# A depthwise convolution on TensorE, with tokens dealt out over partitions

## Chip, cores and metric

One Trainium2 chip, eight cores. Each core runs the same program on one sequence of the batch, and no core waits for another. The metric is the device time of the slowest core in microseconds (us).

## What is computed

The reference has two layers. Each has a token mixer and a gated feed-forward part, both with RMS norms, and scale and shift from a conditioning vector. What matters here is branch B of the mixer, 384 channels wide:

```
h = a * sigmoid(g)                                 # a, g: two blocks of the input projection
h = causal_depthwise_conv(h, conv_w, conv_b)       # 31 taps per channel
y_b = silu(layer_norm(h, conv_norm_g, conv_norm_b))
y = concat([rms_norm(y_a), rms_norm(y_b), rms_norm(y_c)]) @ w_out
x = x + g1 * rms_norm(y)
# then: u = causal_depthwise_conv(rms_norm(x)... @ ffn_up, 3 taps); y = (gelu(ug) * uv) @ ffn_down; x = x + g2 * rms_norm(y)
```

The sequence has 4096 tokens, the model 1024 channels, the feed-forward part 2 x 2816.

## The kernel before

Channels lie on partitions and tokens on the free axis. A tile is T = 512 tokens. There are 8 tiles and 2 layers, so 16 units k, in the order of `ORDER`: two tiles through layer 0, the same two through layer 1, and so on. Three generators per engine make up a unit: `mixer(k)` in 45 stages, `ffn(k)` in 32 (22 "up" stages of 16 matmuls, an empty one, 8 "down" stages of 22 matmuls, an empty one), and `post(k)`. All engines step through them in one order that is written out by hand, the string `SLOT`: while `ffn(k)` runs (u), the stages of `mixer(k + 1)` (m) are placed between its stages, and those of `post(k - 1)` (p).

In `mixer` on TensorE, stages 8 to 10 make the three pairs of gate and value blocks (`B_GLU`, line 394), stage 11 two blocks for the pooling branch, stages 12 and 13 the V blocks (line 417). Stages 14 to 16 are the convolution: for each of three groups of 128 channels, 31 matmuls of 512 columns, one per tap, with a diagonal 128x128 matrix of that tap's weights, accumulate in one PSUM bank (line 429). Their right-hand side is `HC`, the gated product with 30 tokens of halo in front, shifted by one token per tap. The diagonals are built once by VectorE (`diagonals`), stored in HBM (`dg_b`) and loaded by SyncE in pieces of 7 or 8 matrices through the ring `WA` of RA = 4 buffers, which the input and output projections share. Stages 17 to 19 hold the U blocks. Beside them, lines 439 and 444 sum YM and its squares over channels for the layer norm; VectorE spreads mean and reciprocal deviation over a diagonal `D4`; two fp32 matmuls of 512 columns (lines 451 and 456) broadcast them to all partitions, and VectorE subtracts and multiplies (lines 935 and 947). Stages 20 to 22 are pooling and spatial gating (line 469), 24 to 26 the sums for the branch norms. Stages 28 to 35 are the output projection (line 492), which waits for `YT`, written by eight VectorE products (line 974) in stage 27.

ScalarE evicts the convolution (line 680), computes tanh and the affine part of the layer norm (lines 721 and 723) and the logarithm and exponential of the norms. VectorE does two products per half block of an up stage (lines 1029 and 1032), the last one frees the PSUM pair (line 1036). GpSimd multiplies the gated halves into `AT` (line 1239) and adds to the residual `X`. SyncE issues all loads of cast weights: `WU` (RU = 3) and `WD` (RD = 3) for the up and down matrices. For the first tile, GpSimd loads the fp32 weights with a cast and SyncE stores them as bf16 in HBM.

A bank or a buffer is reused after a counter of its consumer, for example:

```
for tap in range(lo, hi):
    mm = pe.matmul(out, lhsT=w[:, tap - lo, :], rhs=HC[:, c, tap:tap + T], start=tap == 0, stop=tap == 30)
mm.then_inc(p_dg, 1)
```

## Time and profile before

| | |
|---|---|
| median of 3 runs | 3806.52 us (3804.48 to 3807.66) |
| the profiled execution | 3799.4 us, span of its slowest core (2) 3797.9 us |
| spans of the eight cores | 3760.4 to 3797.9 us, mean granted TensorE clock 0.940 to 0.946 |
| busy share of the span | PE 85%, PEld 38%, DVE 57%, ACT 53%, POOL 27% |
| chain that ended last | PE 53%, DVE 15%, DMA 12%, issue 9%, ACT 8% |
| costliest groups | L544 1320.4 us, L558 644.2 us, L429 336.0 us of TensorE |
| DMA | 551.05 MB in 188693 packets, mean 145 GB/s |

PE is TensorE's matmuls, PEld its weight loads (they overlap), DVE VectorE, ACT ScalarE, POOL GpSimd, SP SyncE. A busy time is the union of the records of an engine or line; a mean is that of one record, and records of pipelined matmuls overlap. An idle time is given with what ended it. The granted clock is a share of 2.4 GHz.

### The profile page before, as it was taken

What the parts mean: (1) busy time and instruction counts of PE and PEld (TensorE: products, weight loads), DVE (VectorE), ACT (ScalarE), POOL (GpSimd) and SP (SyncE); (2) the same over time, 40 slices, a digit from 0 to 9 for tenths busy, and PEclk for the clock granted to TensorE, in tenths of its full rate; (3) what the DMA queues carried; (4) which work ended last, traced back from release to release, by engine and by line L of the source; (5) the groups of instructions that cost most, each with busy time, mean ns of one, the idle gap of its engine ahead of it and who ended that gap; (6) DMA issues with size and microseconds to landing.
All of it is one profiled execution on the core that took longest, in us unless ns stands there. A gap on an engine that the chain in (4) does not pass through costs nothing.

```text
span 3797.9 us, 54792 instructions; the slowest of 8 cores (3760.4 to 3797.9 us)
## 1 busy us (share of the span) xinstructions
PE 3226.8 (85%) x15368; PEld 1443.7 (38%) x15368; DVE 2164.1 (57%) x3597; ACT 2019.1 (53%) x3459; POOL 1027.5 (27%) x786
## 2 busy tenths in 40 slices
PE   2568876888798899989989898988989899989997
PEld 1323323434334343434434343443434344444443
DVE  2444553565365665656566665656566565656574
ACT  1253543554456555465555655565565556556553
POOL 1222241242232323223222323222232322222142
PEclk8778888998999999999999999999999999999998
DMA  8879667576654444434344453433344453333343
GB/s 184 198 169 190 183 149 179 127 169 178 159 178 138 139 162 121 138 111 130 111 159 149 144 166 116 141 108 120 118 146 164 146 168 120 130 113 117 117 134 112
DMA packets 188693, 551.05 MB, mean 145 GB/s; under 512 B 21488, under 2 KB 29168, under 8 KB 182256
## 3 DMA queue, kind: packets, MB, share of 16 engines
q1 hardware_dynamic: 167824, 476.07, 39.1%
q0 software_dynamic: 20576, 71.48, 11.9%
q8 instruction: 134, 2.20, 0.2%
q14 instruction: 159, 1.30, 0.1%
HBM read 549.92 MB, written 69.01 MB: 163 GB/s over the span
## 4 chain that ended last, share of the span: by engine, by line
PE 53%; DVE 15%; DMA 12%; issue 9%; ACT 8%; POOL 1%; SPq 1%; DVEq 0%; ACTq 0%; POOLq 0%
PE PU L544 17%; PE PU L558 12%; PE PM L429 8%; PE PM L394 6%; PE PM L492 5%; DVE ACC L1029 5%; DVE YF L1049 3%; ACT VN L700 3%; DVE ACC L1032 2%; PE PM L417 2%; DVE YM L860 2%; PE SM L386 2%; DMA down_b<-WD 1%; DMA WA<-dg_b 1%; DMA up_b<-WU 1%
## 5 line engine op out<-in xcount | busy, mean ns | idle before, releaser
L544 PE MATMUL PU<-HTF,WU 128*128 128x512 bf16 x5632 | 1320.4, 393 | 158.5 <-DVE ZT L1036 122.5
L544 PEld LDWEIGHTS PU<-HTF,WU 128*128 128x128 bf16 x5632 | 556.2, 100 | 888.5 <-issue 301.2
L1239 POOL TENSOR_TENSOR AT<-ACC 128x512 bf16<-128x512 f32 x352 | 452.3, 1285 | 1414.1 <-ACT ACC L801 1413.6
L1029 DVE SCALAR_TENSOR_TENSOR ACC<-PU,PV,ACC 128x511 f32<-128x511 f32 x704 | 524.8, 745 | 448.0 <-ACT ACC L796 437.0
L796 ACT ACTIVATE ACC<-PU,PV 128x512 f32<-128x512 f32 x704 | 536.0, 773 | 397.9 <-PE PU L544 387.6
L558 PE MATMUL PU<-AT,WD 128*128 128x512 bf16 x2816 | 644.2, 386 | 39.3 <-DMA WD<-down_c 35.5
L1032 DVE SCALAR_TENSOR_TENSOR ACC<-PU,PV,ACC 128x510 f32<-128x510 f32 x704 | 526.6, 748 | 75.0 <-DVE ACC L1029 1.8
L558 PEld LDWEIGHTS PU<-AT,WD 128*128 128x128 bf16 x2816 | 277.0, 99 | 382.9 <-issue 72.2
L394 PE MATMUL PM<-HTM,WA 128*128 128x512 bf16 x1408 | 354.1, 403 | 54.2 <-ACT HTM L632 28.2
L429 PE MATMUL PM<-HC,WA 128*128 128x512 bf16 x1488 | 336.0, 383 | 34.0 <-DMA WA<-dg_b 34.0
L985 DVE SCALAR_TENSOR_TENSOR YM<-YM,DV,SSM 128x512 f32<-128x512 f32 x128 | 183.2, 1500 | 317.7 <-ACT SSM L613 317.7
L1223 POOL TENSOR_TENSOR X<-X,YM 128x512 f32<-128x512 f32 x128 | 206.5, 1646 | 370.7 <-DVE YM L985 370.7
L1253 POOL TENSOR_TENSOR X<-X,YF 128x512 f32<-128x512 f32 x128 | 199.5, 1588 | 338.8 <-DVE YF L1049 338.8
L492 PE MATMUL PM<-HTM,WA 128*128 128x512 bf16 x1024 | 240.2, 383 | 20.9 <-DMA WA<-w_out_c 9.9
L801 ACT ACTIVATE ACC<-ACC 128x512 f32<-128x512 f32 x352 | 218.9, 622 | 69.5 <-DVE ACC L1038 68.8
L394 PEld LDWEIGHTS PM<-HTM,WA 128*128 128x128 bf16 x1408 | 140.6, 102 | 252.3 <-issue 117.5
L429 PEld LDWEIGHTS PM<-HC,WA 128*128 128x128 bf16 x1488 | 145.2, 98 | 214.1 <-issue 43.5
L1049 DVE SCALAR_TENSOR_TENSOR YF<-YF,DV,SSF 128x512 f32<-128x512 f32 x128 | 154.2, 1264 | 122.7 <-ACT SSF L818 122.7
L809 ACT ACTIVATE SQF<-PU 128x512 bf16<-128x512 f32 x128 | 75.9, 593 | 273.8 <-PE PU L558 264.1
L997 DVE TENSOR_TENSOR ACC<-X,SSM 128x512 f32<-128x512 f32 x128 | 78.5, 684 | 224.2 <-ACT SSM L613 224.2
L386 PE MATMUL SM<-SQM,onesb 128*128 128x512 bf16 x432 | 149.5, 392 | 49.7 <-ACT SQM L605 44.0
L605 ACT ACTIVATE SQM<-YM 128x512 bf16<-128x512 f32 x240 | 137.4, 618 | 63.8 <-PE SM L386 34.9
(131 smaller groups left out, 2766.6 us busy)
## 6 DMA issues: line engine op xcount, KB each, us to landing
WU<-up_b SPq DMA_DIRECT2D x308, 512.0 KB, 3.4
WD<-down_b SPq DMA_DIRECT2D x224, 352.0 KB, 3.0
WA<-w_in_b SPq DMA_DIRECT2D x154, 256.0 KB, 2.8
WA<-dg_b SPq DMA_DIRECT2D x144, 256.0 KB, 3.0
WA<-w_out_b SPq DMA_DIRECT2D x112, 256.0 KB, 2.7
YF<-mod_c POOLq DMA_DIRECT2D x24, 1024.0 KB, 15.8
WU<-up_c POOLq DMA_DIRECT2D x44, 512.0 KB, 7.6
up_b<-WU SPq DMA_DIRECT2D x44, 512.0 KB, 6.5
```

The lines of the kernel that those rows point to most:

```text
L386: pe.matmul(out, lhsT=onesb[:], rhs=SQM[:, i % 4, :], start=c == 0, stop=c == n - 1).then_inc(p_sqm, 1)
L394: mm = pe.matmul(out, lhsT=w[:, kc, :], rhs=HTM[:, kc, :], start=kc == 0, stop=kc == 7)
L429: mm = pe.matmul(out, lhsT=w[:, tap - lo, :], rhs=HC[:, c, tap:tap + T], start=tap == 0, stop=tap == 30)
L492: mm = pe.matmul(out, lhsT=w[:, kc, :], rhs=YT[:, kc, :], start=kc == 0, stop=kc == 7)
L544: mm = pe.matmul(PU[:, pair, g, :], lhsT=WU[:, i % RU, kc, g * 128:(g + 1) * 128], rhs=HTF[:, kc, :], start=kc == 0, stop=kc == 7)
L558: mm = pe.matmul(PU[:, pair, m % 2, :], lhsT=WD[:, i % RD, kc, :], rhs=AT[:, 11 * half + kc, :], start=half == 0 and kc == 0, stop=half == ...
L796: act.activation(out=ACC[:, n % 3, g, :], in_=PU[:, pair, g, :], func=AF.Identity, scale=PV[:, l, PV_FW + 88 + jj:PV_FW + 89 + jj], bias=P ...
L801: act.activation(out=ACC[:, n % 3, 0, :], in_=ACC[:, n % 3, 0, :], func=AF.Gelu).then_inc(a_gl, 1)
L1029: n = step(v.scalar_tensor_tensor(out=acc[:, g, 1:T], in0=PU[:, pair, g, 0:T - 1], scalar=fw(1, jj), in1=acc[:, g, 1:T], op0=ALU.mult, op1 ...
L1032: n = step(v.scalar_tensor_tensor(out=acc[:, g, 2:T], in0=PU[:, pair, g, 0:T - 2], scalar=fw(0, jj), in1=acc[:, g, 2:T], op0=ALU.mult, op1 ...
L1049: v.scalar_tensor_tensor(out=YF[:, m, :], in0=YF[:, m, :], scalar=DV[:, l, 24 + m:25 + m], in1=SSF[:], op0=ALU.mult, op1=ALU.mult).then_in ...
L1239: g.tensor_tensor(out=AT[:, j - 1, :], in0=acc[:, 0, :], in1=acc[:, 1, :], op=ALU.mult).then_inc(g_at, 1)
```

## The change

Within a tile, token 4q + r goes to position q of phase r. `HR` holds 12 groups of 32 channels; partition 32r + i holds phase r of channel i of the group, 128 positions and a halo of 8. One 128x128 matrix then mixes four phases of 32 channels: for each of 9 shifts `sh` it holds the taps of lags 4 sh + s - r, and 9 matmuls of 128 columns per group replace 31 of 512 per 128 channels: 108 per unit instead of 93.

VectorE writes the gated product in the order of phases into `HP` (it shares memory with `UU`), and 16 DMAs on SyncE, each of 32 partitions and 3 x 128 bf16 elements per partition, move it to `HR`. Bias, layer norm and tanh work in the new layout: ScalarE's bias additions become 12 of 128 columns each, the statistics use the matrices `SEL` and `blkb`, the broadcasts are 128 columns wide, VectorE's subtraction becomes one instruction and its multiplication 12. The norm scale moves from ScalarE to VectorE. After the branch norm, 12 VectorE products write `HR` again, 16 DMAs bring it back to `YB`, and three copies on GpSimd put the tokens in order in `YT`. `mixer` gets two more stages ahead of the output projection, and `SLOT` is rewritten. The pieces of `dg_b` are 9 matrices, 288 KB. The diff, cut:

```diff
-DGP = [(0, 8), (8, 16), (16, 24), (24, 31)]
+
+
+NG, NS, HALO, Q = 12, 9, 8, T // 4
...
-p p u m u m p u m u m u m u u u m m u u m u m m m p m u u m m u m u u
-u u m u m m m m m u m u m u m m u m m u u m m m m m m m m m m m u m u
-m u m u m m u m m u u
+p p u m u p m u m u m u m m m u u m u m m m p m u u u m m u u m u u m
+u m u m m m u u m u m m u u m m u m u m m m u u m m m m m m m m m m m
+u m u m u m m m u m m u u
 """
-NM, NF, NP = 45, 32, 4
+NM, NF, NP = 47, 32, 4
...
+    HP = UU.bitcast(BF16)[:, 0:3 * T].rearrange("p (c r q) -> p c r q", c=3, r=4)
+    YB = HP
+
+    HRG = HR[:].rearrange("p (c b) q -> p b c q", b=4)
+
     U3 = UU[:, 0:1024].rearrange("p (c t) -> p c t", c=2)
...
+            def sum_phases(k, out, c0, c1):
+                for c in range(c0, c1):
+                    i = Q_N * k + Q_BR + 2 + c
+                    pe.wait_ge(a_sqm, i + 1)
+                    for j in range(4):
+                        mm = pe.matmul(out[:, 0:Q], lhsT=blkb[:], rhs=SQM[:, i % 4, j * Q:(j + 1) * Q], start=c == 0 and j == 0, stop=c == 2 and j == 3)
+                    mm.then_inc(p_sqm, 1)
...
                     out = bank_free(k, B_CONV + c)
-                    pe.wait_ge(mb[bank(k, B_GLU + 2 * c + 1)[0]], bank(k, B_GLU + 2 * c + 1)[1] + 1)
+                    pe.wait_ge(d_hr, 256 * (k + 1))
                     pe.wait_ge(a_halo, 4 * k + 1)
-                    for q in range(4):
-                        lo, hi = DGP[q]
-                        w = a_landed(k, A_DG + 4 * c + q)
-                        for tap in range(lo, hi):
-                            mm = pe.matmul(out, lhsT=w[:, tap - lo, :], rhs=HC[:, c, tap:tap + T], start=tap == 0, stop=tap == 30)
+                    for j in range(4):
+                        w = a_landed(k, A_DG + 4 * c + j)
+                        for sh in range(NS):
+                            mm = pe.matmul(out[:, j * Q:(j + 1) * Q], lhsT=w[:, sh, :], rhs=HR[:, 4 * c + j, HALO - sh:HALO - sh + Q],
+                                           start=sh == 0, stop=sh == NS - 1)
...
                 out = bank_free(k, B_BM)
-                pe.wait_ge(v_d4, 2 * k + 1)
...
                 in_block(k, A_U + 2, B_U2)
                 yield
...
+                pe.wait_ge(v_me, k + 1)
+                pe.matmul(out[:, 0:Q], lhsT=ME[:, 1].rearrange("p s h -> p (s h)"), rhs=identf[:], start=True, stop=True).then_inc(p_bc, 1)
                 for c in range(2):
...
+                sum_phases(k, out, 0, 2)
+                yield
+                sum_phases(k, out, 2, 3)
                 sm_free(k, U_BRA)
...
-                pe.wait_ge(v_yt, 8 * k + 8)
+                yield
+                yield
+                pe.wait_ge(v_yt, 5 * k + 5)
+                pe.wait_ge(g_yb, 3 * k + 3)
                 for m in range(8):
...
-                    act.activation(out=YM[:, 3 + c, :], in_=PM[:, b, :], func=AF.Identity, bias=PV[:, l, PV_CB + c:PV_CB + c + 1]).then_inc(mb[b], 1)
+                    for j in range(4):
+                        i = act.activation(out=YM[:, 3 + c, j * Q:(j + 1) * Q], in_=PM[:, b, j * Q:(j + 1) * Q], func=AF.Identity,
+                                           bias=PV[:, l, PV_CB + 4 * c + j:PV_CB + 4 * c + j + 1])
...
-                    i = 6 * k + 3 + c
+
+                def norm_bias(c):
                     if c < 2:
                         act.wait_ge(v_ct, 2 * k + c + 1)
                     else:
                         act.wait_ge(mb[bank(k, B_BR)[0]], bank(k, B_BR)[1] + 1)
-                    if c == 0:
-                        act.wait_ge(mb[bank(k, B_GLU + 3)[0]], bank(k, B_GLU + 3)[1] + 1)
-                    elif c == 1:
-                        act.wait_ge(mb[bank(k, B_GLU + 5)[0]], bank(k, B_GLU + 5)[1] + 1)
+                    for j in range(4):
+                        z = YM[:, 3 + c, j * Q:(j + 1) * Q]
+                        i = act.activation(out=z, in_=z, func=AF.Identity, bias=PV[:, l, PV_CNB + 4 * c + j:PV_CNB + 4 * c + j + 1])
+                    i.then_inc(a_si, 1)
+
...
-                    act.activation(out=TH[:, i % 2, :], in_=YM[:, 3 + c, :], func=AF.Tanh, scale=DV[:, l, 32 + c:33 + c],
-                                   bias=DV[:, l, 35 + c:36 + c]).then_inc(a_si, 1)
-                    act.activation(out=YM[:, 3 + c, :], in_=YM[:, 3 + c, :], func=AF.Identity, scale=PV[:, l, PV_CNG + c:PV_CNG + c + 1],
-                                   bias=PV[:, l, PV_CNB + c:PV_CNB + c + 1]).then_inc(a_si, 1)
+                    act.wait_ge(a_si, done)
+                    act.activation(out=TH[:, (6 * k + 3 + c) % 2, :], in_=YM[:, 3 + c, :], func=AF.Tanh, scale=0.5).then_inc(a_si, 1)
+
+                norm_bias(0)
+                norm_bias(1)
+                half_tanh(0, 6 * k + 1)
+                norm_bias(2)
+                half_tanh(1, 6 * k + 2)
+                half_tanh(2, 6 * k + 4)
...
+                    v.wait_ge(g_yb, 3 * k)
                 for c in range(3):
...
-                                           op0=ALU.add, op1=ALU.mult).then_inc(mb[ba], 1)
+                    v.scalar_tensor_tensor(out=HP[:, c].rearrange("p r q -> p q r"), in0=TH[:, (6 * k + c) % 2, :].rearrange("p (q r) -> p q r", r=4),
+                                           scalar=1.0, in1=PM[:, ba, :].rearrange("p (q r) -> p q r", r=4), op0=ALU.add, op1=ALU.mult).then_inc(mb[ba], 1)
                     yield
                 yield
...
                 bm = bank(k, B_BM)[0]
                 br_ = bank(k, B_BR)[0]
                 v.wait_ge(p_bc, 2 * k + 1)
+                yb = YM[:, 3:6, :].rearrange("p c (j q) -> p (c j) q", j=4)
+                v.tensor_tensor(out=yb, in0=yb, in1=PM[:, bm, 0:Q].unsqueeze(1).broadcast_to([128, NG, Q]), op=ALU.subtract).then_inc(mb[bm], 1)
+                v.wait_ge(g_crs, k + 1)
+                v.tensor_copy(out=ME[:, 1], in_=S4[:, 3, :].unsqueeze(2).broadcast_to([128, 4, 32])).then_inc(v_me, 1)
+                yield
+                v.wait_ge(p_bc, 2 * k + 2)
+                v.wait_ge(mb[bm], bank(k, B_BM)[1] + 1)
                 for c in range(3):
...
-                    else:
-                        v.wait_ge(mb[bm], bank(k, B_BM)[1] + 1)
-                    i = v.tensor_tensor(out=YM[:, 3 + c, :], in0=YM[:, 3 + c, :], in1=PM[:, br_, :], op=ALU.mult)
+                    for j in range(4):
+                        z = yb[:, 4 * c + j, :]
+                        i = v.scalar_tensor_tensor(out=z, in0=z, scalar=PV[:, l, PV_CNG + 4 * c + j:PV_CNG + 4 * c + j + 1], in1=PM[:, br_, 0:Q],
+                                                   op0=ALU.mult, op1=ALU.mult)
...
-                for br in range(3):
+
+                i = R_N * k + R_BR + 1
+                v.wait_ge(a_rs, i + 1)
+                v.wait_ge(a_halo, 4 * k + 4)
+                for j in range(NG):
+                    h = v.scalar_tensor_tensor(out=HR[:, j, HALO:HALO + Q], in0=yb[:, j, :], scalar=PV[:, l, PV_BRC + j:PV_BRC + j + 1], in1=SSM[:, i % 3, 0:Q],
+                                               op0=ALU.mult, op1=ALU.mult)
+                h.then_inc(v_yp, 1)
+                for br in (0, 2):
                     i = R_N * k + R_BR + br
                     v.wait_ge(a_rs, i + 1)
                     for c in BRANCH[br]:
                         v.scalar_tensor_tensor(out=YT[:, c, :], in0=YM[:, c, :], scalar=PV[:, l, PV_BR + c:PV_BR + c + 1], in1=SSM[:, i % 3, :],
                                                op0=ALU.mult, op1=ALU.mult).then_inc(v_yt, 1)
...
+            def conv_blocks(i):
+                l, h = divmod(i, 4)
                 if i >= 2:
                     v.wait_ge(d_dgst[i - 2], 16)
-                v.tensor_tensor(out=DGS[:, i % 2], in0=identh[:].unsqueeze(1).broadcast_to([128, 31, 128]),
-                                in1=PV[:, l, PV_CW + 31 * c:PV_CW + 31 * c + 31].unsqueeze(2).broadcast_to([128, 31, 128]),
+                v.tensor_tensor(out=DGS[:, i % 2].rearrange("p k (s h) -> p k s h", s=4),
+                                in0=identh[:].rearrange("p (s h) -> p s h", s=4).unsqueeze(1).broadcast_to([128, 27, 4, 32]),
+                                in1=WT4[:, l, 27 * h:27 * h + 27, :].unsqueeze(3).broadcast_to([128, 27, 4, 32]),
                                 op=ALU.mult).then_inc(v_dg, 1)
...
-                for _ in range(8):
-                    yield
+                for _ in range(9):
+                    yield
+
+                g.wait_ge(d_yb, 256 * (k + 1))
+                for c in range(3):
+                    g.tensor_copy(out=YT[:, 3 + c, :].rearrange("p (q r) -> p q r", r=4), in_=YB[:, c].rearrange("p r q -> p q r")).then_inc(g_yb, 1)
...
+                sp.wait_ge(mb[bank(k, B_GLU + 5)[0]], bank(k, B_GLU + 5)[1] + 1)
+                for r in range(4):
+                    for b in range(4):
+                        sp.dma_start(out=HRG[32 * r:32 * r + 32, b, :, HALO:HALO + Q], in_=HP[32 * b:32 * b + 32, :, r, :]).then_inc(d_hr, 16)
...
+                sp.wait_ge(v_yp, k + 1)
+                for r in range(4):
+                    for b in range(4):
+                        sp.dma_start(out=YB[32 * b:32 * b + 32, :, r, :], in_=HRG[32 * r:32 * r + 32, b, :, HALO:HALO + Q]).then_inc(d_yb, 16)
+                yield
+                yield
                 for m in range(8):
...
+def _taps(w):
+    out = np.zeros((4, 32, NG, NS, 4), np.float32)
+    for r in range(4):
+        for sh in range(NS):
+            for s in range(4):
+                lag = 4 * sh + s - r
+                if 0 <= lag <= 30:
+                    out[r, :, :, sh, s] = w[30 - lag].reshape(NG, 32).T
+    return out.reshape(128, NG * NS * 4)
+
```

## Rows read from the trace of the kernel before

**Rows 1.** Windows of one period: start:end, length, busy PE PEld DVE ACT POOL, clock, DMA, GB/s.

```profile
2784.00:2838.00 54.00, 43.91 (x199) 18.91 (x198) 45.91 (x76) 37.21 (x56) 23.85 (x17) 1.00 0.39 127
2838.00:2902.00 64.00, 64.00 (x306) 29.63 (x304) 37.05 (x71) 27.05 (x45) 14.34 (x9) 1.00 0.57 184
2902.00:2938.00 36.00, 27.96 (x145) 13.04 (x143) 26.14 (x47) 26.62 (x56) 6.96 (x5) 0.86 0.40 139
2938.00:2999.00 61.00, 58.33 (x267) 25.81 (x266) 22.47 (x30) 34.95 (x61) 14.16 (x9) 1.00 0.48 143
sum 215.00, PE 194.20 PEld 87.40 DVE 131.57 ACT 125.83 POOL 59.31; mean PE 48.55 PEld 21.85 DVE 32.89 ACT 31.46 POOL 14.83
```

**Rows 2.** Groups by line and form: busy us, mean ns | idle before, releaser.

```profile
L544 PE MATMUL PU<-HTF,WU 128*128 128x512 bf16 x5632 | 1320.4, 393 | 158.5 <-DVE ZT L1036 122.5 <-DMA WU<-up_c 23.9 <-DMA WU<-up_b 7.7
...
L429 PE MATMUL PM<-HC,WA 128*128 128x512 bf16 x1488 | 336.0, 383 | 34.0 <-DMA WA<-dg_b 34.0
...
L429 PEld LDWEIGHTS PM<-HC,WA 128*128 128x128 bf16 x1488 | 145.2, 98 | 214.1 <-issue 43.5
...
L680 ACT ACTIVATE YM<-PM,PV 128x512 f32<-128x512 f32 x48 | 33.0, 687 | 237.4 <-PE PM L429 237.4
...
L723 ACT ACTIVATE YM<-YM,PV 128x512 f32<-128x512 f32 x48 | 38.9, 809 | 0.0
...
L700 ACT ACTIVATE VN<-YM,VST 128x64 bf16<-128x64 f32 x384 | 130.4, 435 | 0.0
...
L1239 POOL TENSOR_TENSOR AT<-ACC 128x512 bf16<-128x512 f32 x352 | 452.3, 1285 | 1414.1 <-ACT ACC L801 1413.6
```

**Rows 3.** Timeline of PE: start us, length us, line, count.

```profile
2848.67 2.76 PE L417 MATMUL PM<-WV,HTM 128*128 128x384 bf16 x16
...
2860.78 6.87 PE L429 MATMUL PM<-HC,WA 128*128 128x512 bf16 x31
...
2906.09 0.46 PE L444 MATMUL SM<-onesb,SQM 128*128 128x1 bf16 x12
...
2909.78 1.10 PE L451 MATMUL PM<-D,onesf 128*128 128x512 f32 x2
...
2920.80 4.62 PE L544 MATMUL PU<-HTF,WU 128*128 128x512 bf16 x16
```

**Rows 4.** Timeline of DVE, in the first up blocks.

```profile
3000.39 4.76 DVE L1049 SCALAR_TENSOR_TENSOR YF<-YF,DV,SSF 128x512 f32<-128x512 f32 x4 [4.97 <-ACT SSF L818]
...
3005.07 0.74 DVE L1029 SCALAR_TENSOR_TENSOR ACC<-PU,PV,ACC 128x511 f32<-128x511 f32 x1
...
3008.39 0.75 DVE L1029 SCALAR_TENSOR_TENSOR ACC<-PU,PV,ACC 128x511 f32<-128x511 f32 x1
...
3038.86 4.90 DVE L860 TENSOR_TENSOR YM<-YM,SSM 128x512 f32<-128x512 f32 x8
```

**Rows 5.** Timelines of PE and DVE around the output projection.

```profile
2938.18 9.66 PE L558 MATMUL PU<-AT,WD 128*128 128x512 bf16 x44
...
2948.29 5.34 PE L492 MATMUL PM<-HTM,WA 128*128 128x512 bf16 x24 [0.45 <-DVE HTM L974]
...
2942.44 5.39 DVE L974 SCALAR_TENSOR_TENSOR HTM<-YM,PV,SSM 128x512 bf16<-128x512 f32 x8 [4.23 <-ACT SSM L754]
```

**Rows 6.** Timeline of SP's first issues; DMA issues (count, KB, us to landing).

```profile
3.46 0.43 SPq L1448 DMA_DIRECT2D IC<-ic  x1
...
3.94 1.02 SPq L1449 DMA_DIRECT2D INVW<-invw  x1
...
5.63 20.98 SPq L1454 DMA_DIRECT2D SQF<-sgub  x12
...
WA<-dg_b SPq DMA_DIRECT2D x144, 256.0 KB, 3.0
```

**Rows 7.** Timeline of DVE: the same instruction of periods 4 and 16.

```profile
1038.67 0.20 DVE L1007 TENSOR_TENSOR CORR<-ZT,PV 128x44 f32<-128x44 f32 x1
...
3643.49 0.20 DVE L1007 TENSOR_TENSOR CORR<-ZT,PV 128x44 f32<-128x44 f32 x1
```

165 lines of the change are left out of this document (87 added, 78 removed).

## The prediction

> **What bounds the kernel now.** I read the windows of one period first. From the first slots of the channel-mixer part of unit k to the same point of unit k+1 is 215.0 us, and TensorE is busy 194.2 us of it; VectorE has 131.6, ScalarE 125.8 [rows 1]. The reader is to see that the four stretches differ. In the first (54 us; call it A: first up blocks, norms) TensorE has 43.9 and VectorE 45.9: VectorE sets the pace. In the second (B, 64 us; input projection, convolution) TensorE is busy all 64.0 and VectorE 37. In the third (C, 36 us; U blocks, norm statistics, gating) nobody is full: TensorE 28, VectorE 26, ScalarE 27, at a granted clock of 0.86; chains of small steps set it. In the fourth (D, 61 us; down and output projections) TensorE has 58.3.
>
> The groups by line say where VectorE holds TensorE: of the idle time before the up matmuls 122.5 us is the wait for VectorE's release of the PSUM pair [rows 2]. The timelines of single engines then give pace and order [rows 3 to 6]. Twelve periods run from 1038.67 to 3643.49, so 217.1 us each [rows 7]; the first three are longer, held by cast weight loads.
>
> **Step 1, the convolution matmuls.** Removed: 93 of 512 columns per unit. 31 of them take 6.87 us, less the drain of the last, which makes 0.2165 us each (16 of 384 columns take 2.76 us, 0.1625 each) [rows 3]: 20.1 us. Added: 9 x 12 = 108 of 128 columns. The trace has no such stream. From 512 and 384 columns the pace is columns/2.4 GHz plus about 3 ns, so 0.056 us. Bound below: 12 one-column matmuls, each with 128 columns of weights, take 0.46 us, 0.027 each, so the weight load doesn't hold the pace under that and 0.053 us of columns is the floor. Bound above: the weight load's own record, 0.098 us [rows 2, 3]. I take 0.056, since the one-column row shows loads overlapping: 6.0 us, so **-14.1 us** (with 0.098: -9.5). The Trainium skill's page "TensorE: Matmul & The Clock Gate", section "Back-to-back issue gap", states about 81 ns per matmul for a sustained N=128 stream with weight loads. By it the step would be 20.1 - 8.7 = -11.4 us. No run here shows such a stream.
>
> **Step 2, the two fp32 broadcasts** shrink from 512 to 128 columns. One takes 1.10 us for its two passes [rows 3]; three quarters of the part that grows with columns, about 0.65 us each, goes: -1.3 us in C, beside chains.
>
> **Step 3, the slots.** The written-out order is changed too. Before, 11 up blocks stood until the first gate block had passed and 8 during B; after, 8 and 8, and 6 instead of 3 in C. In A an up block costs VectorE 3.32 us (3005.07 to 3008.39) [rows 4]. Work there: 11 x 3.32 + 9.5 for the YF products + 4.9 for L860 = 50.9 of the window's 54 us [rows 1]; after, 8 x 3.32 + 14.4 = 41.0. With between none and all of the 3.1 us of waits kept, A falls by 10 to 13 us: **-11**. B is the sum of TensorE's work, so step 1 comes off whole: 64 to 50 us, while VectorE needs 8 x 3.32 + 12 = 38 us: covered. If the cover were thinner by 11 us, VectorE would be next.
>
> C gains three up blocks, 3 x 16 x 0.2165 = 10.4 us of TensorE and 10 us of VectorE, and has 8 us of TensorE idle to put them in [rows 1]. But VectorE (26 + 10) and ScalarE come close to full: ScalarE evicts the convolution in 12 pieces for 3, and adds 12 bias pieces for 3 whole-row ones. A 512-column eviction is 0.69 us, a 64-column one 0.34 [rows 2]; 128 columns I put at 0.37. That is 24 x 0.37 = 8.9 against 3 x 0.69 + 3 x 0.81 = 4.5 us (0.81: the whole-row one that it replaces) [rows 2], +4.4, of which most lies in C. The third up block there waits for the PSUM pair. I put C at 36 + 10.4 - 3.3 (idle filled) - 1.3 + 2 = 43.8, **+8** (bounds: +2, all idle filled; +12, nothing filled and ScalarE's share on the path).
>
> **Step 4, the relayout forward.** SyncE issues 16 DMAs after the last gated product. Back-to-back issues at the start stand 0.48 us apart (3.46 to 3.94) [rows 6]; 16 are 7.7 us, and a load lands 3.0 us after its issue [rows 6]: 10.7 us. TensorE has in the meantime the V blocks (2 x 2.6) and three up blocks (10.4), 15.6 us. Hidden, 4.9 us to spare. Behind it on SyncE stand the up-weight loads; the first is needed after the V blocks and the first convolution block, with three buffers ahead: hidden too. Without this cover it would cost 10.7.
>
> **Step 5, the relayout back.** This one is on the path. Before, VectorE starts its eight branch products 4.3 us after D's first matmul, and the output projection starts at 2948.29, 10.1 us after it, with two down blocks as cover and 0.45 us of wait [rows 5]. After: VectorE and ScalarE leave C later, because three up blocks stand there, and lag by one more up block (3.3): the products start about 7.6 us after D's start; 12 products of 128 columns: eight of 512 take 5.39 us, 0.66 each, so between 2.0 (columns only) and 7.9 (as many as instructions), nearer the lower: 3.2; 16 issues 7.7; landing 3.0; three bf16 copies on GpSimd, whose 512-column product of two operands is 1.29 us [rows 2]; one operand, so 0.5 to 1.3 each, say 0.9: 2.7. Sum 24.2 us. Cover: three down blocks, 14.4 us, plus about 2 us that the first waits for the last AT product. So TensorE waits 7 us. SyncE holds the sixth down piece behind these 16 issues, until about 21 us; it falls into the same wait. The output part then starts 14.1 us later, one down block (4.8) has moved ahead of it, and a gap of this length gives a stretch of half clock: 16 up matmuls at 1.2 GHz part of the way took 4.62 instead of 3.6 us [rows 3]: +1. D: 14.1 - 4.8 + 1 = **+10**. Bounds: +3 (issues of 0.32 us, copies of 0.5, products of 2.0 us, start not late), +20 (products 7.9, late start, copies 1.3, half clock longer).
>
> **Sum.** -11 - 14 + 8 + 10 = -7 a period; one microsecond back (0 to 4) for the denser weight traffic of B (12 x 288 KB instead of 3 MB, plus small packets, in 50 instead of 64 us at a DMA share of 0.57 [rows 1]): -6. Twelve periods: -72. The three early periods I leave at zero, as the cast loads hold them. Start: the first mixer runs alone, both relayouts bare (10.7 + 14), its convolution 14 shorter, and a fourth block of weights has to be built and stored ahead of it; I put the start at +8, between +11 for the relayouts alone and, if the cast loads cover them, nothing. Total **-64 us**. The profiled execution took 3799.4 us (span 3797.9); less 64 is 3735. The median of the runs is 0.19% above it: **3742 us**.
>
> **Rivals.**
> (a) *The up blocks fill C and the path back costs little* (the start not late, short issues). C +4, D +4: -16 a period, 3806.5 - 184 = 3622. For it: C has 8 us idle, and nothing else needs SyncE. Against: 16 issues alone are half of D's cover. Its nearer half (3650 to 3690) is likelier than its end.
> (b) *A small matmul is held by its weight load.* At 0.098 us, B's gain is 4.6 less: -1.4 a period, about 3797, on the edge of no change. For it: the load's record is longer than the 0.053 us of columns. Against: the one-column row. By the 81 ns of the Trainium skill's page "TensorE: Matmul & The Clock Gate" it would be 2.7 less, -3.3 a period, 3774.
> (c) *Slower: SyncE's issues.* INVW's issue at the start takes 1.02 us, and the 12 of SQF behind it 1.75 each, with the queues full [rows 6]. At 1.07 a DMA the way back costs 9.4 more and the way there passes its cover by 4: -6 + 13.4 = +7.4 a period, about 3806.5 + 97 = 3903; at 1.75 some 4170. It decides where the way back costs 5.3 us more (64 over 12 periods), 0.33 per issue, so from 0.81 us an issue. For it: each DMA is cut into 96 strips of 256 bytes, and they pile up behind weight loads. Against: DMA share is 0.40 to 0.57, not 1.
> That the change doesn't do what it says is no case: the pieces, buffers and matmuls are all in the diff.
>
> **Numbers.** Forecast 0.42, (a) 0.22, (b) 0.14, (c) 0.22. What this measurement can tell from no change is 0.2%, 7.6 us. Faster: nearly all of the forecast and (a), half of (b): 0.69. Same: half of (b), a rest of the forecast: 0.07. Slower 0.24, (c) and the forecast's upper edge. Of the forecast's own range, with C and D at their bounds, 3680 to 3800. The range of 8 in 10 reaches into (a) and (c): 3645 to 3865.
>
> **What would show it.** Convolution groups of 36 matmuls in 2.1 us (wrong: 3 us and more); no idle before the first of them; TensorE idle before the first output block about 7 us, released by GpSimd's copies; issues on SyncE some 0.5 us apart in runs of 16; the up blocks in A fewer at the same VectorE pace; C at about 44 us. The prediction is wrong if the issues stand apart by more than 0.81 us, or if that wait is under 2 or over 13 us.

## The result and the profile after

The changed kernel takes **3954.9 us** (median, 3947.7 the lowest); the kernel before, run beside it, 3807.1. The ratio is **1.0375**, 95% interval 1.0341 to 1.0408: slower by 3.75%, where 3742 us and "faster" were forecast, and outside the range of 3645 to 3865. Some runs were disturbed (one die of four cores at a lower clock): ratios and comparisons leave them out, and where the profiled execution was such a run (e2, e13), the cores of the other die are read.

The profiled execution took 3954.3 us (span 3952.8). Its 16 periods, by the same instruction as in [rows 7]:

```profile
1099.22 0.20 DVE L1062 TENSOR_TENSOR CORR<-ZT,PV 128x44 f32<-128x44 f32 x1
...
3797.01 0.20 DVE L1062 TENSOR_TENSOR CORR<-ZT,PV 128x44 f32<-128x44 f32 x1
```

Twelve periods of 224.8 us, against 217.1: **+7.7 each, +92 in all**. The part ahead of them (start and three early periods) ends at 1099.2 instead of 1038.7: **+60**. The tail has 155.8 against 154.4. These are the slowest cores; on the mean of all eight the period goes from 216.6 to 224.6 and the early part from 1024.9 to 1089.7. Between the cores of one run the early part differs by up to 42 us (before) and the period by up to 2, so that a small difference between two slowest cores says nothing unless the means agree.

One period in the windows that answer to [rows 1], same columns, A, B, C and D from the top:

```profile
3131.80:3175.20 43.40, 35.52 (x151) 15.09 (x154) 36.50 (x57) 31.46 (x47) 20.03 (x14) 0.96 0.39 131
3175.20:3231.40 56.20, 50.31 (x312) 26.04 (x315) 38.48 (x67) 27.93 (x53) 14.27 (x9) 1.00 0.67 220
3231.40:3284.20 52.80, 40.22 (x201) 18.48 (x204) 40.45 (x78) 33.85 (x77) 9.90 (x8) 0.87 0.39 131
3284.20:3356.80 72.60, 59.99 (x258) 26.09 (x264) 23.46 (x37) 33.39 (x59) 17.19 (x12) 0.93 0.37 109
```

| stretch | before | forecast | after |
|---|---|---|---|
| A | 54 | 43 | 43.4 |
| B | 64 | 50 | 56.2 |
| C | 36 | 44 | 52.8 |
| D | 61 | 71 | 72.6 |

TensorE's busy time fell from 194.2 to 186.0 us a period: the matmuls got cheap. The period got longer because TensorE now stands idle in B, C and D (5.9, 12.6 and 12.6 us; before 0, 8.0 and 2.7). The groups by line and form (busy us, mean ns | idle before, releaser):

```profile
L455 PE MATMUL PM<-HR,WA 128*128 128x128 bf16 x1728 | 119.4, 230 | 55.1 <-DMA HR<-PA 29.2 <-DMA WA<-dg_b 21.6 <-ACT YM L691 3.6
...
L918 DVE SCALAR_TENSOR_TENSOR PA<-TH,PM 128x512 bf16<-128x512 f32 x48 | 116.7, 2432 | 42.9 <-PE PM L421 41.3
...
L709 ACT ACTIVATE YM<-PM,PV 128x128 f32<-128x128 f32 x192 | 54.6, 366 | 73.1 <-PE PM L455 73.0
...
L1271 POOL COPY HTM<-PA 128x512 bf16<-128x512 bf16 x48 | 48.2, 1039 | 285.2 <-DMA PA<-HR 285.2
```

The convolution has 119.4 us against 336.0 [rows 2]. But the gated product (L918), which now writes two-byte elements 256 bytes apart so that the tokens lie dealt, takes 2.43 us; in the kernel before it took 0.69:

```profile
L868 DVE SCALAR_TENSOR_TENSOR HC<-TH,PM 128x512 bf16<-128x512 f32 x48 | 33.0, 688 | 82.2 <-PE PM L394 81.7
```

ScalarE's eviction of 128 columns (L709) takes 366 ns, as estimated. In TensorE's timeline (start, length, what it waited for in brackets) the places where it stands are these, from B to D:

```profile
3178.21 3.61 PE L421 MATMUL PM<-HTM,WA 128*128 128x512 bf16 x16 [1.13 <-DVE PA L918]
...
3183.81 3.61 PE L421 MATMUL PM<-HTM,WA 128*128 128x512 bf16 x16 [1.98 <-DVE PA L918]
...
3188.38 1.89 PE L421 MATMUL PM<-HTM,WA 128*128 128x512 bf16 x7 [0.96 <-DVE PA L918]
...
3206.37 2.18 PE L455 MATMUL PM<-HR,WA 128*128 128x128 bf16 x36 [0.54 <-DMA HR<-PA]
...
3244.82 0.56 PE L478 MATMUL PM<-identf_s,ME 128*128 128x128 f32 x2 [3.40 <-ACT ME L722]
3245.44 3.36 PE L421 MATMUL PM<-HTM,WA 128*128 128x512 bf16 x8
...
3253.30 0.58 PE L487 MATMUL PM<-DD,PWb 128*128 128x512 bf16 x1 [2.97 <-DVE YM L993]
3253.68 9.55 PE L574 MATMUL PU<-HTF,WU 128*128 128x512 bf16 x31
...
3274.83 5.30 PE L574 MATMUL PU<-HTF,WU 128*128 128x512 bf16 x16 [3.57 <-DVE ZT L1091]
...
3304.70 1.01 PE L588 MATMUL PU<-AT,WD 128*128 128x512 bf16 x2 [8.50 <-DMA WD<-down_b]
...
3309.78 5.41 PE L522 MATMUL PM<-HTM,WA 128*128 128x512 bf16 x24
```

B: 4.1 us of waits for the spread-out product, then the forward leg, almost hidden (0.54), and 0.86 us for the up weights queued behind it. C: three waits of 3.0 to 3.6 us, with matmuls in part at 1.2 instead of 2.4 GHz behind each (8 in 3.36 us instead of 1.89, 31 in 9.55 instead of 6.87, 16 in 5.30 instead of 3.61). D: 8.50 us of wait, but for a weight load and not for GpSimd's copies. D in the timelines of the other engines:

```profile
3286.89 2.69 SPq L1408 DMA_DIRECT2D WD<-down_b  x2
3287.63 3.24 DVE L1022 SCALAR_TENSOR_TENSOR HR<-YM,PV,SSM 128x128 bf16<-128x128 f32 x12 [4.59 <-ACT SSM L799]
...
3290.94 10.22 SPq L1467 DMA_DIRECT2D PA<-HR  x16
...
3301.39 8.67 SPq L1408 DMA_DIRECT2D WD<-down_b  x4
3302.56 3.02 POOL L1271 COPY HTM<-PA 128x512 bf16<-128x512 bf16 x3 [16.98 <-DMA PA<-HR]
```

Twelve products in 3.24 us, 16 issues in 10.22 (0.64 each), the copies done at 3305.58, 21.4 us after D's start at 3284.20. The third down piece's second half is queued behind the 16 issues on SyncE: it is issued at 3301.39 and TensorE goes on with it at 3304.70. It then has the rest of that piece to do before the output blocks, which start at 3309.78 without a wait: the copies had been done for 4.2 us. So in this kernel it is the late weights that set the start of the output blocks; with the weights in time the copies would (e5).

### The profile page after: what moved, and what is told of

It reads as the page before. It is cut to its first block, busy times and chain, and to the rows that moved or that the text cites. A ratio compares the mean times of both kernels' runs of the same rounds, so it can differ in the third digit from the quotient of the medians.

```text
span 3952.8 us, 56520 instructions; the slowest of 8 cores (3914.6 to 3952.8 us)
## 1 busy us (share of the span) xinstructions
PE 3060.1 (77%) x15472; PEld 1423.0 (36%) x15752; DVE 2271.0 (57%) x3837; ACT 2037.9 (52%) x3763; POOL 1068.4 (27%) x835
## 4 chain that ended last, share of the span: by engine, by line
PE 31%; DVE 26%; issue 12%; DMA 11%; ACT 9%; SPq 8%; POOL 2%; DVEq 0%; ACTq 0%; POOLq 0%; another core or an unknown queue 0%
PE PU L574 11%; PE PU L588 9%; DVE ACC L1084 7%; PE PM L522 5%; DVE ACC L1087 4%; SPq L1467 4%; DVE YF L1104 3%; SPq L1442 3%; ACT ACC L843 2%; DVE PA L918 2%; DVE YM L907 2%; PE PM L421 2%; ACT SQM L635 1%; PE SM L404 1%; DVE YM L993 1%
## 5 line engine op out<-in xcount | busy, mean ns | idle before, releaser
L574 PE MATMUL PU<-HTF,WU 128*128 128x512 bf16 x5484 | 1346.3, 402 | 187.6 <-DVE ZT L1091 146.0
L574 PEld LDWEIGHTS PU<-HTF,WU 128*128 128x128 bf16 x5632 | 568.0, 103 | 920.4 <-issue 360.7
L588 PE MATMUL PU<-AT,WD 128*128 128x512 bf16 x2738 | 660.8, 395 | 183.4 <-DMA WD<-down_b 112.4
L421 PE MATMUL PM<-HTM,WA 128*128 128x512 bf16 x1373 | 368.3, 410 | 98.5 <-DVE PA L918 44.2
L522 PE MATMUL PM<-HTM,WA 128*128 128x512 bf16 x1007 | 240.9, 385 | 35.5 <-POOL HTM L1271 29.4
L635 ACT ACTIVATE SQM<-X 128x512 bf16<-128x512 f32 x192 | 115.5, 627 | 96.0 <-POOL X L1282 82.4
L455 PE MATMUL PM<-HR,WA 128*128 128x128 bf16 x1728 | 119.4, 230 | 55.1 <-DMA HR<-PA 29.2
```

The lines of the kernel that those rows point to most:

```text
L421: mm = pe.matmul(out, lhsT=w[:, kc, :], rhs=HTM[:, kc, :], start=kc == 0, stop=kc == 7)
L522: mm = pe.matmul(out, lhsT=w[:, kc, :], rhs=YT[:, kc, :], start=kc == 0, stop=kc == 7)
L574: mm = pe.matmul(PU[:, pair, g, :], lhsT=WU[:, i % RU, kc, g * 128:(g + 1) * 128], rhs=HTF[:, kc, :], start=kc == 0, stop=kc == 7)
L588: mm = pe.matmul(PU[:, pair, m % 2, :], lhsT=WD[:, i % RD, kc, :], rhs=AT[:, 11 * half + kc, :], start=half == 0 and kc == 0, stop=half == ...
L635: act.activation(out=SQM[:, n % 4, :], in_=in_, func=AF.Square).then_inc(a_sqm, 1)
```

## The experiments

For each kernel the table gives the profiled execution, the end of the early part, the mean of the twelve periods, and the ratio to the kernel before with its interval, where there is one. For e2 and e13 the early part and the period are those of cores 7 and 5.

| kernel | us | early | period | ratio |
|---|---|---|---|---|
| before | 3799 | 1038.7 | 217.1 | 1 |
| after | 3954 | 1099.2 | 224.8 | 1.0375 |
| e1 read with a stride | 3912 | 1089.2 | 222.2 | 1.0290 (1.0255 to 1.0325) |
| e2 no way back | 3796 (median) | 1053.9 | 215.3 | 0.9969 (0.9953 to 0.9985) |
| e3 before, small matmuls | 3697 | 1040.9 | 208.1 | 0.9723 (0.9704 to 0.9742) |
| e4 before, new order | 3848 | 1036.2 | 221.1 | |
| e5 back on GpSimd | 3937 | 1091.1 | 224.0 | 1.0375 (1.0308 to 1.0443) |
| e6 old order | 4053 | 1108.5 | 231.8 | 1.0645 (1.0610 to 1.0681) |
| e7 nothing moved | 3735 | 1031.0 | 211.9 | 0.9826 (0.9776 to 0.9876) |
| e8 e1 + e5 + e6 | 3984 | 1097.1 | 227.6 | 1.0471 (1.0438 to 1.0504) |
| e9 e1 + shared and sooner | 3814 | 1079.0 | 214.6 | 1.0050 (1.0006 to 1.0094) |
| e10 e1 + e5 + fourth piece | 3858 | 1085.0 | 217.9 | |
| e11 e9 + fourth piece | 3864 | 1077.4 | 218.6 | 1.0156 (1.0101 to 1.0211) |
| e12 e3, no pooling adds | 3643 | 1030.7 | 204.8 | 0.9613 (0.9433 to 0.9794) |
| e13 e9, adds on GpSimd | 3823 (lowest) | 1063.2 | 215.8 | 1.0053 (1.0017 to 1.0088) |
| e14 before, adds on GpSimd | 3803 | 1043.0 | 216.9 | |
| e15 e9, copies on VectorE | 3816 | 1070.4 | 215.5 | 1.0048 (0.9984 to 1.0112) |
| e16 e13 + e15 | 3827 | 1075.6 | 216.0 | 1.0052 (1.0023 to 1.0081) |
| e17 e15, DD sooner | 3798 | 1066.5 | 214.4 | 0.9996 (0.9977 to 1.0015) |
| e18 before, DD sooner | 3807 | 1041.9 | 217.4 | 0.9989 (0.9971 to 1.0008) |

### e1: the stride moved from the write to the reads

```diff
-out=HP[:, c].rearrange("p r q -> p q r"), in0=TH[...].rearrange("p (q r) -> p q r", r=4)
+out=HP[:, c],                             in0=TH[...].rearrange("p (q r) -> p r q", r=4)   # in1 likewise
```

> The gated product is written in the order of phases with contiguous 2-byte elements, and the stride of four elements lies on its two fp32 inputs instead; same result. Theory 1: the scattered 2-byte write is what makes this product 2.43 us instead of 0.69, its 3 x 1.74 us a unit hold up VectorE and through it TensorE in B and C; with the stride on the read side it takes about 0.7 us, the waits of the input blocks on it go, a period falls by 4 to 6 us, in all 3955 - 70 = about 3885 us. Rival: a stride of four costs the same on whichever side, 2.4 us stay, 3955 us. Rival 2: it becomes short, but VectorE had room in B, and the time stays within 10 us of 3955.

```profile
L918 DVE SCALAR_TENSOR_TENSOR PA<-TH,PM 128x512 bf16<-128x512 f32 x48 | 51.3, 1069 | 55.7 <-PE PM L421 54.4
```

The product falls from 2.43 to 1.07 us and TensorE no longer waits for it. It is worth 2.6 us a period and 10 early (3.2 and 8 on the mean of the cores), 43 in all, less than the 70 expected. In B the 4.1 us of waits go, and those for the forward leg and the up weights shrink to 0.22 and 0.37; but in D the wait for the down weights grows from 8.50 to 9.95.

### e2: no way back

The conv products go straight into the output projection's operand, in dealt order; the 16 DMAs and the three copies are left out, so the projection mixes tokens.

```diff
-h = v.scalar_tensor_tensor(out=HR[:, j, HALO:HALO + Q], in0=yb[:, j, :], ...)
+h = v.scalar_tensor_tensor(out=YT[:, 3 + j // 4, (j % 4) * Q:(j % 4 + 1) * Q], in0=yb[:, j, :], ...)
```

> The relayout back is left out (16 DMAs, the three copies): VectorE's 12 products write YT themselves, in the order of phases, so the order of tokens in that branch isn't restored. Theory: the way back is the largest loss, the output blocks start about 11 us after D's start instead of 25, the wait for the down weights behind SyncE's issues goes, a period falls by 10 to 12 us: 3955 - 150 = about 3805. Rival: most of that delay is the late end of VectorE's and ScalarE's work in C, which stays: 3 to 4 us a period, about 3905.

3796 us, 9 below what was expected: the way back costs 9.5 us a period and 45 us early, 159 in all, more than the whole loss.

### e3 and e4: the two halves of the change that move nothing, each in the kernel before

e3 gives the kernel before nine matmuls of 128 columns for 31 of 512 (its convolution then computes something else) and keeps the order; e4 keeps the matmuls and takes the new order of slots.

```diff
-for tap in range(lo, hi):
-    mm = pe.matmul(out, lhsT=w[:, tap - lo, :], rhs=HC[:, c, tap:tap + T], ...)
+for sh in range(9):
+    mm = pe.matmul(out[:, 128 * q:128 * q + 128], lhsT=w[:, min(sh, hi - lo - 1), :], rhs=HC[:, c, ...128 columns], ...)
```

> The kernel before, in its old order of slots, in which the convolution is 36 matmuls of 128 columns per 128 channels instead of 31 of 512 (no relayout; what it convolves isn't the reference's). Theory: the matmuls run at 56 ns, 14 us a period come off TensorE's work, and as VectorE has 37 us of work in B for then 50 us of time, they come out whole: 3807 - 14 x 15 = about 3600. Rival: with the convolution gone short, VectorE is no longer caught up at the start of C, C grows, and only half comes out: about 3700.

> The kernel before with the changed kernel's order of slots (less its two extra mixer stages), convolution and layout as before. Theory: A loses 11 us of a period and C gains as much, as C's idle is made of chains that up blocks don't fill: within 20 us of 3807. Rival: the order itself is worse by what C grew in the changed kernel beyond the 8 us forecast: 3807 + 8 x 12 = about 3900. Rival 2: up blocks fill C's idle where VectorE isn't late: 3807 - 60 = about 3747.

e3 gains 9.0 us a period and not 14.1: B falls to 51.4 us, C rises to 40.1. e4 loses 4.0. In its period C has 50.2 us (from 2696.92 to the second row below), 13.6 more than before by the same two instructions (2901.61 to 2938.18), for three up blocks worth 10.4:

```profile
2736.36 6.44 PE L544 MATMUL PU<-HTF,WU 128*128 128x512 bf16 x16 [4.40 <-DVE ZT L1036]
...
2747.13 14.40 PE L558 MATMUL PU<-AT,WD 128*128 128x512 bf16 x66
```

The last up block of C waits 4.40 us for its PSUM pair and then takes 6.44 us where 16 such matmuls take 3.61 at full clock. The 8 us that TensorE had idle in C were not filled: they are 10.4 in e4.

### e5: the way back issued by GpSimd

```diff
-sp.wait_ge(v_yp, k + 1)      # and 16 x sp.dma_start(out=YB[...], in_=HRG[...])
+g.wait_ge(v_yp, k + 1)       # and 16 x g.dma_start(out=YB[...], in_=HRG[...])
```

> The changed kernel with the sixteen transfers of the way back issued by GpSimd, which holds only the copies behind them, and not by SyncE, whose down-weight loads are queued behind them. Theory 1 (SyncE's 10.2 us of issues hold up the down weights: TensorE waits 8.2 us in D for WD<-down_b): that wait falls under 2 us, part of it comes back as a wait for the copies themselves (they end at about the same time), so 3 to 6 us per period of 12 and about half of that in the three early ones: 3900 us, against 3955. Theory 2 (the way back itself, not the queue, sets D: issues, landing and copies end where they did): TensorE's wait moves to the copies with the same length, and the time stays within 10 us of 3955. If GpSimd issues at 1.0 us each or slower, the way back ends over 6 us later and the kernel is slower than 3955.

Theory 2 is the nearer: 3937 us, 18 below the changed kernel, with the same ratio. The weights now come in time, the period is 0.8 us shorter, and the wait goes over to the copies (GpSimd, then TensorE, in D):

```profile
3276.30 8.73 POOL L1271 DMA_DIRECT2D PA<-HR  x16 [5.87 <-DVE HR L1022]
...
3287.57 3.00 POOL L1276 COPY HTM<-PA 128x512 bf16<-128x512 bf16 x3 [2.54 <-DMA PA<-HR]
```

```profile
3290.93 7.02 PE L522 MATMUL PM<-HTM,WA 128*128 128x512 bf16 x24 [7.29 <-POOL HTM L1276]
```

This is the serial chain: 3.5 us from D's start (3269.01) to the first product, 3.2 products, 8.7 issues, 2.5 landing, 3.0 copies. The output blocks start 21.9 us after D's start, 3.7 sooner than in the changed kernel, and nearly half of that is lost again at once: their first 24 matmuls take 7.02 us here and 5.41 there.

### e6 and e8: the old order under the small matmuls

> The changed kernel with the places that the kernel before gives its up blocks and down pieces: three fewer up blocks ahead of the conv stage, two down pieces moved ahead of the output blocks. Theory 1 (the new order costs C what the order alone cost in the kernel before, +4 us per period: 221.1 against 217.1): 220 to 221 us per period against 224.8, 3905 to 3915 us. Theory 2 (the three up blocks ahead of the conv cover the forward leg, 16 issues in 10 to 14 us with the landing behind them): without them TensorE waits up to 10 us for the dealt halves ahead of the conv, and the time is 3955 to 4050 us.

> The changed kernel with three edits together: the gated product reads with a stride and writes in one run, the way back is issued by GpSimd, and the up blocks stand in the order of before. If the three savings add up (2.6 us per period and 12 us early for the first, 3 to 6 for the second, 4 for the third): 213 to 215 us per period, 3790 to 3830 us, level with the kernel before at 3807. If one of them only uncovers the next wait (the forward leg without its cover, or the copies of the way back): 3850 to 3900 us.

```profile
3288.79 3.61 PE L455 MATMUL PM<-HR,WA 128*128 128x128 bf16 x36 [3.35 <-DMA HR<-PA]
...
3377.59 4.41 PE L588 MATMUL PU<-AT,WD 128*128 128x512 bf16 x11 [9.05 <-DMA WD<-down_b]
...
3403.35 0.59 PE L404 MATMUL SM<-SQM,onesb 128*128 128x512 bf16 x1 [4.97 <-ACT SQM L635]
```

Both were misses: e6 is 99 us slower than the changed kernel, e8 73 us slower than e1. In e6 C shrinks to 37.6 us (3318.9 to 3356.5) and A grows to 57.9, which nearly cancels (-15.2 and +14.5); what is lost lies in B, 58.8 for 56.2, and D, 77.9 for 72.6. Ahead of the convolution TensorE waits 3.35 us for the dealt halves where it waited 0.54, and in D 4.97 us for norm statistics. So the new order is 4 us a period worse with the old convolution and 7 better in the changed kernel: its price can't be read from one half of a change. e8's three savings don't add up; the order outweighs the other two.

### e7: nothing moved

Neither leg; the tokens are not dealt (the convolution then mixes others), and the gated product writes straight to where the convolution reads, in four runs of 128.

> The changed kernel with neither leg of the relayout: the gated product is written in one run straight to where the conv reads it, and the conv's products straight to the output projection. It leaves out the dealing of tokens over partitions, so the conv mixes other tokens; the instructions of TensorE are those of the changed kernel. Against the run without the way back (3796 us) it drops the forward leg's 16 transfers and the spread-out 2-byte writes. Theory 1 (relayout hidden forward except for the spread-out writes, 2.6 us per period and 10 us early): 3755 us. Theory 2 (the forward leg also makes VectorE late at the start of C, through the packed order of its work): period at 208 us or less as in the small-matmul run, 3700 to 3720 us. Either way what is left over the 3699 us of the small matmuls alone is the new order and the smaller pieces of work.

```profile
2993.00:3043.20 50.20, 49.42 (x312) 26.35 (x316) 32.02 (x63) 27.72 (x53) 14.28 (x9) 1.00 0.76 239
3043.20:3095.80 52.60, 40.16 (x202) 18.55 (x204) 40.40 (x77) 33.83 (x76) 10.37 (x8) 0.87 0.39 131
3095.80:3157.60 61.80, 57.85 (x259) 25.64 (x264) 23.46 (x37) 33.66 (x60) 14.18 (x9) 1.00 0.42 122
```

3735 us, between the two theories. So the relayout, both legs and the spread-out write, costs 12.9 us a period (224.8 against 211.9) and 68 us early, 219 us in all. Of the windows, B has 50.2 us, as forecast, and D 61.8, as before the change. **C has 52.6 even so**: the whole excess of C lies in the order and the small pieces, none in the relayout. And this is what the small matmuls are worth with this order: 5.2 us a period. The kernel before, changed one part at a time, adds up to nearly the same: 217.1 - 9.0 (e3) + 4.0 (e4) = 212.1; since e6 and e8 don't add up, this sum alone would prove little.

### e9, e10, e11: a shorter way back, or more cover

e9 computes the products in four groups of three and issues each group's four transfers at once, two by SyncE and two by GpSimd. e10 keeps one block of issues (on GpSimd) and moves the fourth down piece ahead of the output blocks. e11 has both.

```diff
+for b in range(4):
+    for j in range(b, NG, 4): h = v.scalar_tensor_tensor(out=HR[:, j, ...], ...)
+    h.then_inc(v_yp, 1)
...
+for b in range(4):                       # SyncE r 0, 1; GpSimd r 2, 3
+    sp.wait_ge(v_yp, 4 * k + b + 1)
+    for r in range(2): sp.dma_start(out=YB[...], in_=HRG[...]).then_inc(d_yb, 16)
```

> The changed kernel with the gated product read with a stride (as in the first experiment, 3911 us, 222.2 us per period), and with the way back made shorter: the conv products are computed in four groups of three, each group's four transfers are issued as soon as its products stand, two by SyncE and two by GpSimd. The chain in D, worked out from the run with GpSimd's issues (3.5 us to the first product, 3.2 products, 0.6, 8.7 issues, 2.5 landing, 3.0 copies = 21.9 us against 14.6 us of down pieces): the issues now end about 6 us after the first product instead of 12.5. Theory 1 (the length of this serial chain sets D, not the moving of the data): TensorE's 7 to 8 us of waiting falls to 0 to 2, 216 us per period, half as much again early: 3810 to 3830 us, within 0.6% of the kernel before. Theory 2 (the transfers contend with the weights for the DMA engines, and land late however they are issued): 220 to 222 us per period, 3890 to 3911 us.

> The changed kernel with the strided read, the way back issued by GpSimd in one block as before, and the fourth down piece (22 matmuls, 4.9 us) moved ahead of the output blocks, the pieces behind it moved up by one place. Nothing of the way back gets shorter. Theory 1 (cover is what D lacks): the 7.3 us wait for the copies falls to 2 to 3 us; what the piece covered behind the output blocks (the norm statistics) now waits, up to 4 us: 218 to 222 us per period, 3860 to 3900 us. If nothing waits behind: 217 us, 3850. Theory 2 (the wait only moves): 222 us, 3905 us.

> The shorter way back and the fourth piece ahead together. If the shorter way back already fits under three pieces, the fourth ahead only uncovers the norm statistics behind the output blocks: 5 to 40 us slower than the shorter way back alone. If it doesn't fit, the fourth piece takes the rest: up to 30 us faster than it, 3790 to 3810 us, and it passes the kernel before.

In e9, D of one period (GpSimd, SyncE, GpSimd):

```profile
3173.05 4.43 POOL L1273 DMA_DIRECT2D PA<-HR  x8 [3.51 <-DVE HR L1024]
...
3173.63 5.16 SPq L1475 DMA_DIRECT2D PA<-HR  x8
...
3180.48 3.03 POOL L1279 COPY HTM<-PA 128x512 bf16<-128x512 bf16 x3 [3.00 <-DMA PA<-HR]
```

The copies end 15.4 us after D's start (3168.13) instead of 21.4; TensorE's wait, 8.5 us and 9.95 in e1, shrinks to 2.3. The period falls by 7.6 against e1 (6.8 on the mean of the cores), to 214.6: **less than the kernel before**, and the kernel comes within 0.5% of it. The same bytes move; the length of the chain set D, as theory 1 says. Which does more, the earlier issue of each part or the second queue, which also puts half as many issues ahead of the down weights, isn't shown. e10's cover gives 217.9: with e5's saving of 0.8 taken off e1's 222.2, some 3.5 of the piece's 4.9 us count, if the two add up. In e11 the piece has little left to cover and costs 4.0 us a period, 50 us in all, a little more than the 5 to 40 expected.

### e12, e13, e14, e16: VectorE ahead of C

e12 leaves out four of the five pooling adds in e3 (the pooling branch then computes something else); e13 and e14 give all five to GpSimd, in e9 and in the kernel before; e16 is e13 with e15's edit.

```diff
-n = step(v.tensor_tensor(out=PA[:, :, 1:527], in0=ZC[:, :, 1:527], in1=ZC[:, :, 0:526], op=ALU.add))   # and four more
+g.tensor_tensor(out=PA[:, :, 1:527], in0=ZC[:, :, 1:527], in1=ZC[:, :, 0:526], op=ALU.add).then_inc(g_pa, 1)   # and four more
```

> The kernel before with the small conv matmuls alone (3699 us, 208.1 us per period), and four of the five adds of the pooling branch left out of VectorE's work (3.7 us per period; the pooling branch then computes something else). It asks why 14.1 us of shorter conv matmuls gave only 9. Theory 1 (VectorE, whose work for the stage no longer fits, reaches the pooling adds late, and C waits for what stands behind them, 4.05 us for D of line 929): 3 to 4 us per period come back, 204 to 205 us, 3650 to 3665 us. Theory 2 (C is set by the chain of the conv's norm statistics through ScalarE and GpSimd, and the pooling adds lie beside it): at most 1 us per period, 3687 to 3699 us.

> The kernel of the shared and sooner way back (3814 us, 214.6 us per period, 1079.0 us to the end of the early part) with the five pooling adds of VectorE done by GpSimd. Theory 1 (VectorE, late at the start of C, is what keeps the gain of the small matmuls from C): VectorE is rid of 5 us ahead of C, and 2 to 3.5 us per period come back, 211 to 212.5 us per period, 3775 to 3790 us, faster than the kernel before. Theory 2 (GpSimd, which takes 1.3 us and more per add of 512 columns, ends the adds later than VectorE did, or holds up the gated feed-forward products): 214 us per period or more, 3810 us or slower.

> The same edit in the kernel before: the five pooling adds on GpSimd. There VectorE ended them 2.6 us ahead of C. Theory 1 (the change uncovered VectorE; before, TensorE's 20 us of conv matmuls covered it): no gain, 216.5 to 218 us per period, 3790 to 3815 us. Rival (VectorE's load cost C something all along, and the edit is just a better kernel): 2 us or more per period, 3780 us or less.

> Both edits on the kernel of the shared and sooner way back: pooling adds on GpSimd, copies on VectorE. If the two savings add up: 210 to 212 us per period and 1060 to 1070 us early, 3755 to 3780 us, 1% faster than the kernel before. If one undoes the other: that of the better of the two alone.

The first broadcast of C, in e3 and then in e12:

```profile
2828.29 2.04 PE L452 MATMUL PM<-D,onesf 128*128 128x512 f32 x2 [4.05 <-DVE D L929]
```

```profile
3194.00 2.04 PE L452 MATMUL PM<-D,onesf 128*128 128x512 f32 x2 [0.84 <-DVE D L923]
```

In e12 most of the wait goes and 3.3 us a period with it: with the small matmuls VectorE is late for C. But e13 gains nothing (215.8 against 214.6) and e16 nothing over e15, a miss: theory 2. In e16 (VectorE, then ScalarE, then GpSimd):

```profile
3343.31 0.75 DVE L1078 SCALAR_TENSOR_TENSOR ACC<-PU,PV,ACC 128x511 f32<-128x511 f32 x1 [6.51 <-ACT ACC L845]
```

```profile
3342.43 1.45 ACT L845 ACTIVATE ACC<-PU,PV 128x512 f32<-128x512 f32 x2 [6.24 <-POOL AT L1309]
```

```profile
3333.64 1.93 POOL L1253 TENSOR_TENSOR PA<-ZC 128x1052 f32<-128x1052 f32 x1
...
3341.07 2.49 POOL L1309 TENSOR_TENSOR AT<-ACC 128x512 bf16<-128x512 f32 x2 [0.20 <-POOL PB L1261]
```

VectorE is free and waits 6.51 us: GpSimd's adds (7.2 us) hold up its own feed-forward products, those hold the accumulators, and the accumulators hold ScalarE and VectorE. In the kernel before the move changes nothing (216.9 for 217.1, from one execution).

### e15, e17, e18: the copies, and the order inside VectorE

e15 gives e9's three copies to VectorE, so that GpSimd waits for no transfer. e17 adds one moved step: VectorE's four pooling products DD stand right behind the adds, not one up block later. e18 is that step in the kernel before.

```diff
                 n = step(v.tensor_tensor(out=PB[64:128, 1, 15:527], ...))
-                yield
                 v.wait_ge(v_self, n)
                 for g in range(4):    # DD products
...
+                yield
```

> The kernel of the shared and sooner way back with the three copies that put the tokens back in order done by VectorE instead of GpSimd, so that GpSimd waits for no transfer. Theory 1 (the wait on GpSimd's queue holds up the casting loads of the down weights, which TensorE waits 47 us for in the early periods against 35 before): the early part ends 10 to 20 us sooner, at 1060 to 1070 us, and as VectorE is quicker with a copy than GpSimd's 1.03 us, up to 1 us per period: 3790 to 3805 us. Theory 2 (the early loss is the landing of the small transfers themselves under the full DMA load): 3805 to 3815 us, the early part within 4 us of 1079.

> The kernel with the shared and sooner way back and the copies on VectorE (3815 us, 215.5 us per period, early part 1070.4), and VectorE's four pooling products (DD, 3.0 us) directly behind the pooling adds instead of behind the next up block. Nothing is left out and nothing leaves VectorE. Theory 1 (C waits for DD through ScalarE, whose eviction of the first U block and the means behind it wait for it): DD stands 3.3 us sooner, TensorE's waits for ME and YM fall by 2 to 3 us, 212.5 to 213.5 us per period, 3775 to 3795 us, below the kernel before. Theory 2 (the up block that now comes later on VectorE holds ScalarE and TensorE as long as DD did): 215 to 216 us per period, 3810 to 3820 us.

> The same edit in the kernel before, whose pooling adds ended 2.6 us ahead of C. Theory 1 (C did not wait for DD there): within 1 us per period of 217.1 and within 0.2% of 3803 us. If it gains 1 us per period or more, the edit is a gain of its own and says nothing of the change: 3790 us or less.

e15 changes nothing that stands clear of e9. Its slowest core ends the early part 9 us sooner than that of e9, but these are different cores: on the mean of eight the early part goes from 1068.4 to 1067.4 and the period from 214.6 to 214.8. That GpSimd's wait for the transfers holds up the casting loads isn't shown. What ScalarE waited for DD in the twelve periods (us, times, longest), in e15 and in e17:

```profile
ACT PA L729 <- DVE DD L960: 106.5, 12, 10.2
```

```profile
ACT PA L729 <- DVE DD L959: 79.5, 12, 7.0
```

The wait is 2.3 us shorter in each period, of which 1.1 arrive in the period (1.0 on the mean of the cores); 17 us in all, less than the 20 to 40 of theory 1. e17 is the fastest kernel with the relayout: level with the kernel before (0.9996), 3.9% under the changed one. e18 shows no difference. No version with both legs beats the kernel before; e17's period is 2.7 us shorter than its, and the early part, 27.8 longer, takes that back.

## Why the prediction was wrong

It forecast -6 a period, nothing for the early periods and +8 for the start. Measured: +7.7 a period and +60 early. Three terms failed: C (8.8 us a period too low), B (6.2 too low) and the early part (52 us too low). The others came near, some of them in part by luck.

**Step 1 held.** In e7 the timeline of TensorE has groups of both lengths,

```profile
3018.92 2.19 PE L455 MATMUL PM<-HR,WA 128*128 128x128 bf16 x36
...
3027.85 1.18 PE L455 MATMUL PM<-HR,WA 128*128 128x128 bf16 x18
```

so 18 matmuls more take 1.01 us, 0.056 each, as forecast; rival (b) is out. The sustained 81 ns per matmul of the Trainium skill ("TensorE: Matmul & The Clock Gate", section "Back-to-back issue gap") doesn't show here: by it the 18 would take 1.46 us. The weight loads, with 103 ns in their record, lie under the columns of others. **Step 2** held in the record: a broadcast takes 0.46 us (L483, in C) for 1.10; what of it reaches C can't be told apart. **A** came as forecast (43.4 for 43), though its sum of VectorE's work was 5 us too high (50.9, where the row has 45.9 busy). The difference, three up blocks, was right within half a microsecond: VectorE's busy time fell by 9.4 us for the forecast 9.9.

**Step 3, B, failed by 6 us.** The text said "VectorE needs 8 x 3.32 + 12 = 38 us: covered", and VectorE has 38.5. That the two agree is luck: the three products take 5.2 us more than before (3 x 1.74), and four of the five pooling adds, 3.8 us, which ended ahead of C before, now lie in C. And the test was wrong: three products of 2.43 us stand between an input block's matmuls and the release of its PSUM bank, and there 4.1 us are lost in a stretch that VectorE as a whole would cover. The price of the spread-out write wasn't in the sum at all; the product was taken at its old duration. The rest of the 6 us is the 0.54 and 0.86 of waits behind and a convolution group of 2.82 us instead of 2.19. Without the relayout (e7) B has the forecast 50 us.

**Step 3, C, is the largest miss of the period: +8 was forecast, +16.8 measured.** The step assumed that up blocks fill the idle time of C. e4 shows +13.6 from the order alone, above the bound of +12, and e7 +16.6 with nothing moved. By the windows TensorE is busy 12.3 us more in C (27.96 to 40.22: three blocks, 10.4, and matmuls at the lower clock) and idle 4.5 us more (8.0 to 12.6), where the step let the idle time shrink by 3.3. One chain behind it: VectorE, which ended the pooling adds 2.6 us ahead of C before, now starts them 1.2 us ahead and ends DD at 3241.96, and ScalarE holds the first U eviction for it, and behind that the means (ME) that TensorE waits for:

```profile
3242.06 0.60 ACT L728 ACTIVATE PA<-PM 128x512 f32<-128x512 f32 x1 [9.25 <-DVE DD L959]
```

e12 and e17 show this chain in parts: 3.3 us in the kernel before with the small matmuls, 1.1 with the relayout. What each of the three waits would be worth by itself, and so the rest of the 8.8 us, stays open.

**Step 4 held** nearly (0.54 us of wait, and 0.86 for the up weights behind, which it had as hidden), but not by its sum: issues took 0.84 us each here, where it had 0.48 and 4.9 us to spare, and without the up blocks as cover the wait is 3.35 (e6).

```profile
3191.33 13.45 SPq L1442 DMA_DIRECT2D HR<-PA  x16
```

**Step 5 held in size, in part by luck.** D +11.6 for +10, wait 8.5 for 7; 21.4 us to the last copy for 24.2: shorter up to the first product (3.4 for 7.6) and in landing (1.4 for 3.0), longer in the issues (10.2 for 7.7). The step had the down weights behind the issues fall into the wait for the copies; it was the other way round. The wait ended with the weights, the rest of the piece came after it, and the output blocks started 15.5 us later than before for the forecast 14.1, 4.2 us after the last copy. e5, with the weights in time, shows the copies as the releaser and 7.29 us of wait. e2, e5, e9 and e10 together show the mechanism, a serial chain too long for its cover.

**The early part failed: 0 and +8 for +60.** The argument was that the cast loads hold those periods, so nothing else counts. e2 shows 45 us for the way back, e1 10 for the write, e7 the rest of the forward leg. In the first unit no feed-forward work stands beside the mixer, and both legs are bare (TensorE; then SyncE):

```profile
123.69 4.00 PE L455 MATMUL PM<-HR,WA 128*128 128x128 bf16 x36 [14.46 <-DMA HR<-PA]
...
223.83 3.15 PE L522 MATMUL PM<-HTM,WA 128*128 128x512 bf16 x7 [29.41 <-POOL HTM L1271]
```

```profile
200.68 13.41 SPq L1467 DMA_DIRECT2D PA<-HR  x16
```

The start lost 12.7 us of these 44, since TensorE waited 17.1, 8.6 and 8.2 us around the same places before. The early periods lost 48, and TensorE's waits for the down weights being cast grow there from 35.5 us (258 to 1038) to 57.9 (270 to 1099); on the mean of the eight cores from 34 to 53, and without the way back (e2) they are 29. So the way back lengthens a stretch that was bound by transfers already. By which path isn't shown: neither its issues off SyncE (e5) nor the copies off GpSimd (e15) shortens the early part by more than 5 us on the mean of the cores; the shorter chain of e9 takes 13 off it.

**The rivals.** (a) is out: C and D came 16.8 and 11.6 us longer, not 4 each. (c) gave the right sign with the wrong mechanism: its condition, 0.81 us an issue, is met only on the forward leg, where the cover held; on the way back, which it priced, it is 0.64.

The ledger against the forecast: C 8.8, B 6.2, D 1.6, A 0.4, less the 1 us set aside for traffic, is 16 for the one period shown, whose partner in [rows 1] was 2.1 shorter than the mean; over the mean periods it is 13.7, 164 in twelve. With 52 early and 1 in the tail this makes the miss of 219 us between the 3735 forecast for the profiled execution and its 3954.

## What to carry to other kernels

Price a data rearrangement as a serial chain from the last producer to the first consumer (products, issues, landing, copies) in each place where it stands, at the start and under the heaviest DMA load too, and shorten the chain (issue each part when it stands, on two queues) before adding cover: the way back cost 9.5 us a period in one block; shared, in four parts and with the reads strided, both legs together cost about 3 (214.6 against 211.9). In C, where all engines were half idle, the time lay in a chain, and the work moved into it added to it. When the output of an operation is laid out anew, price the stride, try it on the reads (2.43 us fell to 1.07), and look at the bank that the operation holds, not at its engine's sum. And compare a small difference over all cores, not between two slowest ones (e15).

## What the runs showed of the hardware

- One VectorE operation of 512 columns on two operands: 0.69 us with a two-byte result in one run, 1.07 us when the four-byte reads of both step 16 bytes, 2.43 us when the reads are in one run and the two-byte writes step 256 bytes. That is 3.4 ns more per column for the write. The Trainium skill ("Vector Engine (DVE) Microarchitecture Reference", section 5.2) has 2.5 ns per column in all for four-byte results that step 24 words; this case, with two-byte ones, has 4.75 (2432 / 512). The Trainium skill's page "SBUF — State Buffer" (section "Door 1: The DMA port swizzle") says that each access to another 16-byte line pays; the trace agrees in that both spread-out forms are slower than the one run. Why the write pays so much more than the reads no run shows.
- DMAs of 32 partitions with strips of 256 bytes are issued by SyncE in 0.64 us each (16 in 10.22) on the way back and 0.84 (16 in 13.45) on the forward leg, behind four weight loads; simple ones stood 0.48 apart [rows 6]. GpSimd takes 0.55 (16 in 8.73).
- GpSimd does an fp32 operation of about 512 columns in 1.05 to 1.3 us against VectorE's 0.70. Here it was no place for spare work: each of its products releases accumulators that ScalarE and, behind it, VectorE wait for (6.24 and 6.51 us in e16).
- Behind the waits of 3 to 8 us TensorE's next matmuls run in part at 1.2 instead of 2.4 GHz, which the granted clock shows (0.50 of full speed behind the 2.97 us of C, the third number from the end of the row below). Such a wait cost 1.5 to 2.8 us more than it shows: 1.5 behind 3.40 us, 2.7 behind 2.97, 1.7 behind 3.57 (16 in 5.30 us instead of 3.61), 2.8 behind the 4.40 of e4. Shorter waits vary: behind 2.20 us in A, 15 took the usual 3.61; behind 2.14 us in e6, 16 took 5.30. The stretch behind the 2.97 us:

```profile
3253.68:3257.00 3.32, 3.32 (x9) 1.18 (x8) 0.00 (x0) 1.15 (x3) 0.00 (x0) 0.50 0.00 0
```
